# Convolution stage: a fourth split block, low parts made by GpSimd, and the decay sums one block later

**Profile.** One profiled execution on the slowest core, in us unless ns is written; L12 is line 12 of the kernel. 1 busy time (PEld: TensorE's weight loads), 2 busy tenths in 40 slices (PEclk: granted clock), 3 DMA queues, 4 the chain that ended last, 5 costly groups with the idle time before them and its releaser, 6 DMA issues.

```text
span 1239.8 us, 15944 instructions
## 1 busy us (share of the span) xinstructions
PE 1085.6 (88%) x6379; PEld 799.7 (65%) x6379; DVE 668.7 (54%) x1175; ACT 420.5 (34%) x1003; POOL 222.9 (18%) x207
## 2 busy tenths in 40 slices
PE   6899999698896855677699999999888999999987
PEld 5799865366674311132277987886667798788666
DVE  4796958243955100010272556678785345667875
ACT  4757552145734100000255304204334521321422
POOL 0000010331201000000211232242541123223240
PEclk9999999899997987688899999999999999999999
DMA  8433334799269999999965263343332526334210
GB/s 271 142 136 137 136 99 156 234 352 342 116 255 353 407 421 421 421 421 421 379 129 205 73 209 136 132 152 125 136 126 91 187 69 208 136 136 167 106 67 34
DMA packets 94683, 255.57 MB, mean 206 GB/s; under 512 B 9873, under 2 KB 16322, under 8 KB 82322
## 3 DMA queue, kind: packets, MB, share of 16 engines
q1 hardware_dynamic: 90844, 250.92, 55.1%
q0 software_dynamic: 1152, 3.06, 1.0%
q10 hardware_dynamic: 2614, 0.59, 0.3%
HBM read 251.70 MB, written 2.59 MB: 205 GB/s over the span
## 4 chain that ended last, share of the span: by engine, by line
PE 56%; DVE 18%; DMA 16%; ACT 6%; issue 2%; SPq 1%; POOL 1%; ACTq 0%; DVEq 0%; POOLq 0%
PE bank L794 52%; DMA ring<-in_w_gate_dram 6%; DVE ring_r L2277 4%; PE bank L803 3%; DVE acc L2400 3%; DMA bias<-in_w_up_dram 2%; DMA ring<-in_w_down_dram 2%; DMA ring<-in_w_up_dram 2%; DMA ring<-in_w_ada_dram 2%; SPq L714 1%; ACT L1713 1%; ACT ring L1713 1%; DVE ring L2413 1%; ACT xT L1713 1%; ACT oa L1713 1%
## 5 line engine op out<-in xcount | busy, mean ns | idle before, releaser
L3135 POOL CAST w_hi_r<-ring 128x1024 fp32r<-128x1024 f32 x136 | 151.2, 1140 | 622.8 <-DMA ring<-in_w_in_dram 252.9
L2277 DVE TENSOR_TENSOR ring_r<-ring,w_hi_r 128x1024 fp32r<-128x1024 f32 x136 | 184.8, 1388 | 51.7 <-POOL w_hi_r L3135 51.7
L794 PE MATMUL bank<-ring_r,xT_hi 128*128 128x512 f32 (+2 forms) x448 | 171.8, 383 | 0.0
L794 PE MATMUL bank<-w_hi_r,xT_hi 128*128 128x512 f32 (+1 forms) x368 | 147.9, 402 | 6.7 <-DVE xT_r L2282 3.5
L794 PE MATMUL bank<-w_hi_r,xT_r 128*128 128x512 f32 (+1 forms) x368 | 141.6, 385 | 0.0
L794 PE MATMUL bank<-ring,xsT 128*32 128x512 f32 x320 | 78.2, 800 | 22.4 <-DMA ring<-in_w_gate_dram 7.6
L2400 DVE SCALAR_TENSOR_TENSOR acc<-raw,cols,acc 128x256 f32<-128x256 f32 x216 | 86.8, 474 | 17.9 <-ACT acc L1713 17.7
L794 PEld LDWEIGHTS bank<-ring_r,xT_hi 128*128 128x128 f32 x448 | 84.8, 189 | 14.3
L794 PEld LDWEIGHTS bank<-w_hi_r,xT_hi 128*128 128x128 f32 x368 | 69.5, 189 | 31.8 <-issue 9.3
L794 PE MATMUL bank<-xT,ring 128*128 128x256 f32 x384 | 85.1, 382 | 0.0
L794 PEld LDWEIGHTS bank<-xT,ring 128*128 128x128 f32 x384 | 73.1, 191 | 10.5 <-issue 0.6
(11 more groups left out here) (424 smaller groups left out, 2173.0 us busy)
## 6 DMA issues: line engine op xcount, KB each, us to landing
ring<-in_w_in_dram SPq DMA_DIRECT2D x38, 2048.0 KB, 7.9
ring<-in_w_ada_dram SPq DMA_DIRECT2D x12, 2048.0 KB, 8.6
ring<-in_w_gate_dram SPq DMA_DIRECT2D x24, 1024.0 KB, 21.3
ring<-in_w_down_dram SPq DMA_DIRECT2D x20, 1024.0 KB, 26.1
ring<-in_w_out_dram SPq DMA_DIRECT2D x8, 2048.0 KB, 8.3
ring<-in_w_up_dram SPq DMA_DIRECT2D x16, 1024.0 KB, 25.8
bias<-in_w_up_dram SPq DMA_DIRECT2D x6, 1024.0 KB, 25.0
ring<-in_w_in_dram SPq DMA_DIRECT2D x4, 1024.0 KB, 12.8
```

The lines of the kernel that those rows point to most:

```text
L794: return release(nc.tensor.matmul(o, lhsT, rhs, start=start, stop=stop))
L2277: tt(lo, raw_, hi.bitcast(F32), ALU.subtract).then_inc(lo_done.sem, lo_done.one("piece"))
L3135: nc.gpsimd.tensor_copy(hi, raw_).then_inc(hi_done.sem, hi_done.one("piece"))
```

**Old kernel.**

| | before |
|---|---|
| median of 3 runs | 1241.69 us |
| the profiled execution's own time | 1241.56 us |
| its span in the trace | 1239.8 us |
| TensorE matmul (PE) busy | 1085.6 us (88%) |
| VectorE (DVE) busy | 668.7 us (54%) |
| ScalarE (ACT) busy | 420.5 us (34%) |
| GpSimd (POOL) busy | 222.9 us (18%) |
| chain that ended last | PE 56%, DVE 18%, DMA 16%, ACT 6% |
| PE busy, 40 to 60 us / 60 to 80 us | 17.80 / 20.00 us |
| DVE busy, 40 to 60 us / 60 to 80 us | 17.96 / 18.61 us |

**Reference program.**

```python
proj = n @ w_in                                   # n: 256 tokens x 1024
conv_in, gates, scal = split(proj)                # 4608, 2048 and 64 columns
conv = silu(sum(conv_w[j] * shift(conv_in, j - 3) for j in range(7)) + conv_b)
q, k, v, xs, Bm, Cm = split(conv)                 # q and k are normalized per head
g = -exp(A_log) * softplus(scal + dt_bias)        # the decays, summed along the tokens
```

**Patch.** Block 7 is split as well. The low parts of block 1 are still made by VectorE; those of blocks 3, 5 and 7 are made by GpSimd, and TensorE waits for them on a semaphore of their own. TensorE's sums of the decays stand between the pairs of block 2 instead of block 1, and VectorE takes them ahead of tiles 10 and 11 instead of tiles 4 and 5.

```diff
-CONV_SPLIT = (1, 3, 5)
+CONV_SPLIT = (1, 3, 5, 7)
...
-        conv_hi, conv_lo = Steps(sem("conv_hi"), "part"), Steps(sem("conv_lo"), "part")
+        conv_hi, conv_lo, conv_lo_pool = (Steps(sem(n), "part") for n in ("conv_hi", "conv_lo", "conv_lo_pool"))
...
                             if k == 0:
-                                pe.wait_ge(conv_lo.sem, conv_part(s, 2 * j + i))
+                                if s == 0:
+                                    pe.wait_ge(conv_lo.sem, conv_part(s, 2 * j + i))
+                                else:
+                                    pe.wait_ge(conv_lo_pool.sem, 4 * (s - 1) + 2 * j + i + 1)
...
-                if n == 1:
+                if n == 2:
                     pe.wait_ge(load_tri, 16)
                     pe.wait_ge(front_dve.sem, front_dve.at("g"))
...
-            def conv_low(s):
+            def conv_low():
 
                 for i in range(4):
-                    raw_, lo, hi = conv_piece(s, i)
-                    dve.wait_ge(conv_hi.sem, conv_part(s, i))
+                    raw_, lo, hi = conv_piece(0, i)
+                    dve.wait_ge(conv_hi.sem, conv_part(0, i))
                     tt(lo, raw_, hi.bitcast(F32), ALU.subtract).then_inc(conv_lo.sem, conv_lo.one("part"))
...
-                if 4 in two:
+                if 10 in two:
                     decay_sums()
...
-                for s in range(len(CONV_SPLIT)):
-                    if 4 * (CONV_SPLIT[s] - 1) in two:
-                        conv_low(s)
+                if 0 in two:
+                    conv_low()
...
+            for s in range(1, len(CONV_SPLIT)):
+                for i in range(4):
+                    raw_, lo, hi = conv_piece(s, i)
+                    pool.wait_ge(conv_hi.sem, conv_part(s, i))
+                    nc.gpsimd.tensor_tensor(lo, raw_, hi.bitcast(F32), ALU.subtract).then_inc(conv_lo_pool.sem, conv_lo_pool.one("part"))
```

**Estimate beforehand.** It took TensorE, ScalarE and VectorE to limit the convolution in turn, with VectorE ending it: 1241.7 - 6 (wait and slow restart) + 0.5 (late halves, engines disturbing each other) = 1236.2 us, 8 times in 10 between 1233.5 and 1240.2.

**After the run.** The kernel now needs 0.61% more time.

| | before | after |
|---|---|---|
| median | 1241.18 us (6 runs) | 1249.67 us (6 runs) |
| ratio to before | 1 | 1.0061 (95% interval 1.0034 to 1.0087) |
| profiled execution: own time / span | 1241.56 / 1239.8 us | 1246.55 / 1244.4 us |
| VectorE busy | 668.7 us | 680.0 us |
| GpSimd busy | 222.9 us | 268.9 us |

The change made the kernel slower by 0.61%, about 7.6 us by the ratio (the medians lie 8.5 us apart); 1236.2 us was forecast. The profiled execution is the fastest of the six: it is 5.0 us slower than the profiled one before, so the trace shows less than the usual loss.

What follows compares the result with a forecast made beforehand.

Steps and rivals of the forecast that it cites:

- The wait of 5.45 us and the slow restart: TensorE between block 1's halves, waiting for VectorE's g; next half 6.82 us against 6.09; removal gains about 6 us.
- TensorE's shift reaches the end: Convolution's end: ScalarE's tile 18, its norm chain and VectorE move with TensorE; later stages keep the 6 us less 0.5.
- VectorE's later wait: VectorE stands 8.91 us behind ScalarE's norm chain until 103.94 us; claimed to move earlier with TensorE.
- the 0.5 us: Allowance added for VectorE's halves arriving late at block 3 and for VectorE and GpSimd disturbing each other.
- 2.5 us a part: GpSimd's estimated time per low part, 10 us a block, from its 1.27 us for 128x512.
- some 3 us early: Block 3's first low part from GpSimd, claimed ready some 3 us ahead of TensorE; other blocks have longer leads.
- Splitting block 7 as well counts for nothing: Convolution's end: shortens TensorE's work where there is slack; high parts fit ScalarE's 5.49 us wait; counted 0 us.
- The way to a slower time that the prediction named: Blocks 3 and 7: slow GpSimd parts make TensorE wait beyond the 6 us gained, near 1247 us; any slower time 0.08.

**Why the prediction was wrong.**

The prediction forecast 6 us less and the kernel took 7.6 us more. The main cause is that GpSimd's subtractions (they make the low parts of the split blocks) and VectorE's taps (its multiply-and-add instructions of the convolution) do not run side by side. The 216 taps took 107.0 us instead of 86.8, and the convolution handed over 6.3 us later (counted from VectorE's first tap to its first product of the next stage). With all low parts back on VectorE the taps took 86.8 us again, the hand-over was 0.7 us earlier than before, and about 0.38% (4.7 us) of the time came back; with GpSimd doing the same number of subtractions for nobody beside it the time rose by 0.86% (10.7 us) over that.

- **"The wait of 5.45 us and the slow restart go, about 6 us from block 2 on", because TensorE sums the decays a block later.** Right. TensorE ended block 2 at 55.97 us instead of 64.11, from a start 1.0 us sooner: 7.1 us.
- **TensorE's shift reaches the end, less 0.5 us, since VectorE's later wait moves with TensorE.** Wrong in that TensorE lost the shift again in block 3. It needs there the halves of the decay sums, which VectorE makes; their delay was part of the 0.5 us, and TensorE waited 4.13 us for them. Even with GpSimd idle, moving the sums alone left TensorE waits of 1.33 and 3.15 us and a slower half block, and the kernel at 1240.2 us, no measurable gain. Moving the sums moved VectorE's work too, behind its low parts and two more tiles. VectorE's later wait did move with TensorE: TensorE ended block 3 3.1 us late, and the taps behind that wait began 3.1 us late.
- **"2.5 us a part; 0.5 us", which was to cover the two engines disturbing each other as well.** This is the step that failed most. A subtraction that is let in at once does take 2.5 us (four in 10.02 us). But the term that stood in the 0.5 us measured 20.2 us on the taps, against 9.2 us of subtractions that VectorE was rid of. The first subtraction of block 3 took 7.54 us, so that its part came 2.80 us late instead of some 3 us early, and the first of block 7 took 11.80 us. The rows of the kernel before could not show this: GpSimd had no work beside the taps there.
- **Splitting block 7 as well counts for nothing.** Right for the convolution, wrong for the kernel. With block 7 split as the only change the convolution took no longer, but the kernel took 0.25% more (0.14 to 0.35%), about 3.1 us. With block 7's low parts on GpSimd the hand-over is 3.2 us later besides.
- **The way to a slower time that the prediction named** (GpSimd needs three times the estimate for a part and slows the taps, so that TensorE waits for low parts in blocks 3 and 7, near 1247 us) comes nearest to what happened; any slower time had a chance of 0.08. TensorE did wait for low parts in these two blocks, but for 4.45 us in all; the wait of 4.13 us for the halves and the last 3.2 us at the hand-over went through the taps.

The Trainium skill, page "SBUF — State Buffer", section "Who interferes with whom", states the rule that bears on this: a VectorE instruction with two inputs in SBUF contends with a GpSimd instruction that reads SBUF; by its section "Summary: rules for kernel authors" the second one to issue blocks fully until the first finishes. The trace agrees in that an instruction is either held or runs at its own pace: the taps read `raw` and `acc`, the median tap kept its 475 ns, and a held one took up to 2,625 ns, about one subtraction more. It differs in how long the second one stands: a subtraction issued at 114.03 us stood behind 24 taps and not behind one.

Where the held taps fall decides what they cost. Of the 6.3 us at the hand-over 3.1 are there behind block 3: TensorE had gained 7.1 us, and lost more to its waits of 2.80 and 4.13 us and to half blocks of 7.49 and 7.08 us instead of 6.10 and 6.01. With all low parts on VectorE it was 0.7 us early at that point, so the first round of subtractions is worth 3.8 us. The second round, for block 5, held 24 taps for 18.02 us instead of 9.58 and cost nothing there, because VectorE's wait behind them shrank from 8.91 to 6.77 us. The third round, for block 7, added 3.2 us just ahead of VectorE's 23.8 us without a gap; from the taps behind that wait to the hand-over it is 60.7 us, and 57.5 us in the kernel before, in the change without block 7's split, and in the change with all low parts on VectorE. With the low parts of two blocks on GpSimd and nothing else changed, the taps grew by 14.3 us and the time did not move: 9.2 us had left VectorE, and its later wait for ScalarE shrank from 8.91 to 4.97 us. With the decay sums later as well it was 0.43% slower.

Open: where the fourth split block costs its 3.1 us. Not at the hand-over; there the kernel with this block as its only change is 1.3 us late, but these arise in block 1, where TensorE's half block behind the wait for the decays took 8.11 us instead of 6.82 at a granted clock of 0.50 (the lower of TensorE's two levels, 1.2 GHz) instead of 0.78 from 44 to 47 us. In the profiles of all four kernels with four split blocks, a small addition of VectorE behind the mixer's output projection stands 30.9 to 32.9 us behind the issue of the projection's last two weight blocks, and 29.9 us in all four kernels with three; the last block's load took 10.8 us in two profiles of the former and 9.3 us in two of the latter. The executions of the former also spend 2.1 to 3.5 us outside the traced span, those of the latter 1.8 to 1.9 us. The cause of either is open, and the rest has no place yet. Single profiles also differ behind the convolution by TensorE's granted clock between 240 and 280 us: it was 1.00 in all three kernels that leave the decay sums where they were, and 0.83 to 0.95 in all five that move them; whether the move does this is open. The parts of the change do not add up exactly, so the shares above come from the timed runs and the hand-over rows.

**What to carry to other kernels.**

Before moving elementwise work to an idle GpSimd, look at what VectorE does in the same microseconds: if its instructions read two operands in SBUF, count each GpSimd instruction that reads SBUF as time of both engines (here 12 subtractions cost VectorE 20.2 us), and place it where VectorE waits anyway. When a consumer is moved later to end a wait, follow the in-order engine that serves it too: the later place in its queue may be worth as much as the wait.

**What the runs showed of the hardware that was not expected.**

The two engines do not share by a fixed rule of turns. From 114.02 us VectorE ran 24 taps back to back in 9.58 us, undisturbed, while one subtraction that was issued at 114.03 us took 11.80 us; it came through only when VectorE fell idle. After a gap of 0.75 us at 56.4 us GpSimd had its turn, and from then on the engines alternated, one tap for one subtraction, so that a tap of 0.47 us paid 2.1 us each time. A queue without a gap does not always keep the other engine out: a subtraction issued at 82.24 us, 1.0 us behind VectorE's last wait, took its normal 2.52 us in the middle of taps that followed each other without a gap, and the tap issued 0.2 us later took 2.60 us. What decides who is let in first, the runs do not show; in every round the alternation, once begun, lasted until GpSimd's four subtractions were done, and the engine with the short instructions lost most.
